# One fixed order of steps for five queues replaced by another in a one-layer hybrid decoder step

**Trace summary.** How to read it: one execution, slowest core, us unless ns; L and a number is a source line. 1 busy time by engine, 2 the same in 40 slices (tenths; PEclk the granted TensorE clock), 3 DMA queues, 4 the chain that set the end, 5 groups by cost and what they waited for, 6 DMA issues and landing times.

```text
span 971.9 us, 24291 instructions
## 1 busy us (share of the span) xinstructions
PE 941.3 (97%) x10428; PEld 708.6 (73%) x10428; DVE 609.0 (63%) x1051; ACT 430.6 (44%) x835; POOL 366.4 (38%) x456
## 2 busy tenths in 40 slices
PE   3999999999999999999999999999999999999997
PEld 3866888766886588766886588857886677857783
DVE  6988886358753774448753675537754576447654
ACT  7966465333552354432642343433643334414423
POOL 1464440376006630267005640268004650067200
PEclk9999999999999999999999999999999999999999
DMA  9900531001310113001310104001220104001101
GB/s 336 383 18 5 183 96 65 1 14 54 69 42 2 44 35 99 1 1 45 79 54 2 44 24 109 2 1 46 66 66 2 45 23 88 1 1 46 66 7 44
DMA packets 41548, 56.08 MB, mean 58 GB/s; under 512 B 27808, under 2 KB 28633, under 8 KB 41433
## 3 DMA queue, kind: packets, MB, share of 16 engines
q1 hardware_dynamic: 41441, 54.53, 18.2%
HBM read 38.46 MB, written 9.86 MB: 50 GB/s over the span
## 4 chain that ended last, share of the span: by engine, by line
PE 69%; DVE 13%; ACT 8%; DMA 4%; issue 3%; POOL 2%; SPq 1%; DVEq 0%; ACTq 0%; POOLq 0%
PE pj L874 33%; PE op L1161 15%; PE pj L893 8%; DVE A L2234 3%; PE sc L964 2%; DVE xres L2127 2%; DMA h<-xres 1%; ACT xres L1534 1%; PE sc L1205 1%; PE op L1205 1%; ACT w_hi L1505 1%; DMA wo_hi<-in_w_units 1%; PE m L1073 1%; DVE wo_lo L2111 1%; PE pj L926 1%
## 5 line engine op out<-in xcount | busy, mean ns | idle before, releaser
L874 PE MATMUL pj<-h,w_hi 128*128 128x256 f16 (+1 forms) x3456 | 382.3, 264 | 0.5 <-ACT VI L1627 0.3
L874 PEld LDWEIGHTS pj<-h,w_hi 128*128 128x128 f16 x3456 | 308.2, 98 | 50.1 <-issue 9.2
L874 PE MATMUL pj<-h,w_lo 128*128 128x256 f16 (+1 forms) x1728 | 208.1, 263 | 0.0
L874 PEld LDWEIGHTS pj<-h,w_lo 128*128 128x128 f16 x1728 | 157.3, 98 | 17.4
L2234 DVE COPY_PREDICATED A<-cu8w,sc 64x384 f32<-64x384 uint8 (+1 forms) x168 | 74.0, 441 | 34.6 <-PE sc L964 31.3
L715 POOL TENSOR_TENSOR G<-B 128x256 f32<-128x256 f32 x17 | 12.2, 720 | 169.5 <-DVE B L2160 159.0
L2224 DVE COPY A<-sc 64x256 f32<-64x256 f32 x28 | 11.8, 421 | 86.6 <-PE sc L964 86.4
L893 PE MATMUL pj<-w_hi,h 128*128 128x512 f16 (+1 forms) x272 | 63.3, 379 | 0.0
L731 POOL TENSOR_TENSOR G<-G,Q 128x256 f32<-128x256 f32 x17 | 14.1, 828 | 113.9 <-ACT K L1485 96.6
L1161 PE MATMUL op<-wo_hi,m_hi 128*128 128x512 f16 x224 | 53.0, 379 | 0.0
L2452 DVE SCALAR_TENSOR_TENSOR X<-X 128x512 f32<-128x512 f32 x32 | 22.1, 692 | 49.2 <-ACT X L1485 46.8
(11 more groups left out here) (358 smaller groups left out, 1656.3 us busy)
## 6 DMA issues: line engine op xcount, KB each, us to landing
xin<-in_x_prompt SPq DMA_DIRECT2D x16, 512.0 KB, 4.4
wo_hi<-in_w_units SPq DMA_DIRECT2D x16, 512.0 KB, 7.4
xres<-in_x_prompt SPq DMA_DIRECT2D x15, 512.0 KB, 3.6
out_y_prompt<-xres SPq DMA_DIRECT2D x14, 512.0 KB, 2.6
wo_lo<-in_w_units SPq DMA_DIRECT2D x12, 512.0 KB, 7.0
xres<-in_w_out SPq DMA_DIRECT2D x8, 256.0 KB, 3.2
gpost<-in_w_out SPq DMA_DIRECT2D x8, 256.0 KB, 3.0
m_hi<-in_x_prompt SPq DMA_DIRECT2D x1, 512.0 KB, 5.4
```

Source lines behind the costliest of these rows:

```text
L874: m = pe.matmul(b[:, j * T:(j + 1) * T], w[:, k, col + 128 * j:col + 128 * j + 128], h[:, k, :], start=(n == 0 and k == 0), stop=(n == 2 a ...
```

**Starting point.**

| what | value |
|---|---|
| time, median of 3 runs | 974.28 us (973.59 to 974.55) |
| span of the profiled execution | 971.9 us |
| TensorE matmuls, busy | 941.3 us (97%) |
| TensorE weight loads, busy | 708.6 us (73%) |
| VectorE / ScalarE / GpSimd, busy | 609.0 / 430.6 / 366.4 us |
| the chain that ended last, by engine | PE 69%, DVE 13%, ACT 8%, DMA 4%, issue 3%, POOL 2% |

**Task.**

```python
def _layer(x, ...):
    h = _rmsnorm(x, norm_pre[l])
    c = _split_cols(h @ w_in[l])            # 14 groups of 256 columns, and a low-rank one of 16
    # A: gated linear attention, 4 heads; decay from the low-rank columns
    log_a = jax.nn.log_sigmoid((c['a_lr'] @ gla_w_a2[l] + gla_b_a[l])) / GATE_NORM
    o_a, s_gla_new = _chunked_gated_linear(heads(q_a), heads(c['a_k']), heads(c['a_v']), heads(log_a), s_gla)
    o_a = _head_rmsnorm(o_a, gla_norm[l]) * jax.nn.silu(c['a_z'])
    # B: short gated convolution
    u_b = c['b_c'] * c['b_v']
    ext_b = jnp.concatenate([s_conv, u_b], axis=1)
    conv = sum(ext_b[:, j:j + T] * conv_w[l, j] for j in range(CONV_W))
    o_b = c['b_b'] * conv * jax.nn.silu(c['b_z'])
    s_conv_new = ext_b[:, T:]
    # C: as A, with its own forget gate (c_f, c_q, c_i, c_z)
    # D: trailing means over 2/4/8/16 positions, one small matrix per channel group (d_v, d_z)
    mix = jnp.concatenate([o_a, o_b, o_c, o_d], axis=-1)
    return x + _rmsnorm(mix @ w_out[l], norm_post[l]), ...
```

**Modification.** The steps themselves, their data and their waits stay; only their order in the five lists differs. In the steady loop three lists drop tests that always hold there. The hunks below are cut: the start on TensorE, ScalarE and VectorE, the end of tile 0 on TensorE, and in the steady tiles the part that feeds `low_rank(i + 1)` and the first scores. The remaining hunks permute the lists in the same way for tiles 0, 1, the steady tiles and NT.

```diff
# SyncE's DMA queue, steady tiles
                 if i < NT:
                     load_x(i + 1, 1)
                 if i < NT and i + 1 >= TURNED:
+                    turn_upper(i + 1, 0)
                     turn_lower(i + 1, 0)
+                    turn_lower(i + 1, 1)
                     turn_upper(i + 1, 1)
-                    turn_lower(i + 1, 1)
# GpSimd, steady tiles
             for i in range(2, NT):
+                key_exponents(i, 0)
                 exponents(i, 0, 0)
+                exponents(i, 0, 1)
                 factors(i, 0, 0)
-                exponents(i, 0, 1)
                 factors(i, 0, 1)
...
-                key_exponents(i, 0)
# TensorE, start
             transpose_x(0, 0)
             low_rank(0)
+            log_alpha(0)
             transpose_x(1, 0)
-            log_alpha(0)
+            proj(0, "a_q")
             transpose_x(1, 1)
-            proj(0, "a_q")
             proj(0, "a_k")
             low_rank(1)
# TensorE, end of tile 0
             proj(0, "b_c")
             proj(0, "b_v")
+            proj(0, "b_z")
             scores(1, 0, 4)
-            proj(0, "b_z")
+            sample_updates(3)
             tails_out(0)
-            sample_updates(3)
             proj(0, "b_b")
# TensorE, steady tiles
                 values_proj(i, 0, (0,))
+                values_proj(i, 1, (0,))
                 values_proj(i, 0, (1,))
-                values_proj(i, 1, (0,))
-                values_proj(i, 1, (1,))
                 scores(i, 0, 1)
                 proj(i, "c_q", (0,))
+                values_proj(i, 1, (1,))
                 proj(i, "c_q", (1,))
...
                 recall(i, 1)
-                if i < NT:
-                    low_rank(i + 1)
-                else:
-                    tails_out(i)
                 proj(i, "b_z", (0,))
+                low_rank(i + 1)
+                proj(i, "b_z", (1,))
+                log_alpha(i + 1)
                 head_sums(i, 1)
-                proj(i, "b_z", (1,))
# ScalarE, start
             upper(0)
+            upper(1)
             low_rank_out(0)
-            upper(1)
-            x_hi(1, 0)
+            x_norm(1, 1)
             upper(2)
             upper(3)
-            x_norm(1, 1)
             alpha_log(0)
             upper(4)
+            x_hi(1, 0)
             upper(5)
+            upper(6)
+            a_query(0)
             x_hi(1, 1)
-            upper(6)
# ScalarE, steady tiles
                 gate_sigmoid(i, "D")
-                if i < NT:
-                    x_norm(i + 1, 0)
-                    x_hi(i + 1, 0)
...
+                gate_in(i, "A")
                 decays(i, 1)
                 mix_hi(i, "D")
-                gate_in(i, "A")
+                x_norm(i + 1, 0)
+                x_hi(i + 1, 0)
# VectorE, start
             x_scale(0, 0)
+            x_scale(1, 0)
             x_lo(0, 0)
-            x_scale(1, 0)
             lower(0)
             lower(1)
-            x_lo(1, 0)
+            x_scale(1, 1)
             lower(2)
             lower(3)
-            x_scale(1, 1)
             alpha_sum(0)
             lower(4)
+            x_lo(1, 0)
             lower(5)
             x_lo(1, 1)
```

More of the change, by code:

```diff
@@ L584, in _ @@
                 load_res(i - 1, 0)
+                store_y(i - 1, 0)
+                load_res(i - 1, 1)
                 if i < NT:
                     load_x(i + 1, 0)
-                store_y(i - 1, 0)
-                load_res(i - 1, 1)
                 store_y(i - 1, 1)
-                if i < NT and i + 1 >= TURNED:
-                    turn_upper(i + 1, 0)
                 if i < NT:
@@ L1267, in _ @@
             proj(1, "a_k", (0,))
+            scores(0, 0, LAST)
             proj(1, "a_k", (1,))
             proj(0, "c_q")
-            scores(0, 0, LAST)
+            transpose_keys(0, 0)
             tails_in()
@@ L1273, in _ @@
             proj(1, "c_f", (1,))
-            transpose_keys(0, 0)
             values_proj(0, 0)
             proj(1, "c_q", (0,))
-            scores(0, 1, LAST)
+            updates(0, 0)
+            attend(0, 0)
             proj(1, "c_q", (1,))
-            proj(0, "d_v")
-            attend(0, 0)
             recall(0, 0, (0,))
@@ L1289, in _ @@
             head_sums(0, 0)
+            values_proj(1, 0, (0,))
+            scores(0, 1, LAST)
             values_proj(1, 0, (1,))
+            pool_product(0)
+            attend(0, 1)
+            proj(0, "a_z")
             scores(1, 0, 0)
-            attend(0, 1)
-            pool_product(0)
+            sample_updates(1)
             recall(0, 1, (0,))
-            proj(0, "a_z")
-            sample_updates(1)
+            recall(0, 1, (1,))
             scores(1, 0, 1)
-            transpose_keys(0, 1)
-            recall(0, 1, (1,))
-            values_proj(1, 1, (0,))
+            proj(0, "c_z")
             scores(1, 0, 2)
-            proj(0, "c_z")
             recall(0, 1, (2,))
             recall(0, 1, (3,))
+            transpose_keys(0, 1)
+            values_proj(1, 1, (0,))
             updates(0, 1)
+            scores(1, 0, 3)
             values_proj(1, 1, (1,))
-            scores(1, 0, 3)
             head_sums(0, 1)
@@ L1321, in _ @@
             proj(1, "d_z", (0,))
+            proj(1, "d_z", (1,))
+            scores(1, 1, 0)
+            updates(1, 0)
             attend(1, 0)
-            updates(1, 0)
-            scores(1, 1, 0)
-            proj(1, "d_z", (1,))
             pool_product(1)
-            recall(1, 0)
             proj(1, "a_z", (0,))
             scores(1, 1, 1)
+            proj(1, "b_c", (0,))
+            recall(1, 0)
             proj(1, "a_z", (1,))
-            proj(1, "b_c", (0,))
             scores(1, 1, 2)
+            proj(1, "b_c", (1,))
             head_sums(1, 0)
-            proj(1, "b_c", (1,))
             scores(1, 1, 3)
@@ L1342, in _ @@
             proj(1, "b_v", (1,))
+            scores(1, 1, LAST)
+            proj(1, "b_b", (0,))
             transpose_x(2, 0)
-            proj(1, "b_b", (0,))
-            scores(1, 1, LAST)
             proj(1, "b_b", (1,))
             proj(1, "b_z", (0,))
+            proj(1, "b_z", (1,))
             transpose_x(2, 1)
-            proj(1, "b_z", (1,))
+            transpose_keys(1, 1)
+            attend(1, 1)
+            updates(1, 1)
             low_rank(2)
-            transpose_keys(1, 1)
+            recall(1, 1)
             log_alpha(2)
-            updates(1, 1)
+            proj(1, "c_z", (1,))
             proj(1, "c_z", (0,))
-            attend(1, 1)
-            recall(1, 1)
-            proj(1, "c_z", (1,))
             head_sums(1, 1)
             for i in range(2, NT):
+                if not (i < NT):
+                    out_section(0, 1)
                 proj(i, "c_f", (0,))
@@ L1366, in _ @@
                 values_proj(i, 0, (0,))
+                if not (i < NT):
+                    tails_out(i)
+                values_proj(i, 1, (0,))
                 values_proj(i, 0, (1,))
-                values_proj(i, 1, (0,))
-                values_proj(i, 1, (1,))
                 scores(i, 0, 1)
                 proj(i, "c_q", (0,))
+                values_proj(i, 1, (1,))
                 proj(i, "c_q", (1,))
                 out_product(i - 1, 0, 0)
+                if not (i < NT):
+                    out_section(0, 0)
                 scores(i, 0, 2)
@@ L1377, in _ @@
                 proj(i, "d_v", (0,))
+                transpose_keys(i, 0)
                 proj(i, "d_v", (1,))
-                transpose_keys(i, 0)
                 out_product(i - 1, 1, 0)
+                transpose_x(i + 1, 0)
+                scores(i, 1, 1)
+                attend(i, 0)
                 out_product(i - 1, 1, 1)
-                attend(i, 0)
                 updates(i, 0)
-                scores(i, 1, 1)
+                proj(i, "d_z", (0,))
                 recall(i, 0)
                 pool_product(i)
-                proj(i, "d_z", (0,))
                 proj(i, "d_z", (1,))
                 scores(i, 1, 2)
+                proj(i, "a_z", (0,))
                 head_sums(i, 0)
-                proj(i, "a_z", (0,))
-                if i < NT:
-                    transpose_x(i + 1, 0)
                 scores(i, 1, LAST)
+                proj(i, "a_z", (1,))
                 proj(i, "b_c", (0,))
-                proj(i, "a_z", (1,))
-                proj(i, "b_c", (1,))
                 transpose_keys(i, 1)
                 proj(i, "b_v", (0,))
+                proj(i, "b_c", (1,))
                 proj(i, "b_v", (1,))
+                proj(i, "b_b", (0,))
                 updates(i, 1)
+                transpose_x(i + 1, 1)
                 attend(i, 1)
-                if i < NT:
-                    transpose_x(i + 1, 1)
-                proj(i, "b_b", (0,))
                 proj(i, "b_b", (1,))
                 recall(i, 1)
-                if i < NT:
-                    low_rank(i + 1)
-                else:
-                    tails_out(i)
```

(261 more changed lines are left out.)

200 lines of the change are left out of this document (86 added, 114 removed).

**Forecast.** The prediction took TensorE to bound the kernel, nearly always at a matmul from 24 us on, so only its waits count. Its terms, -3 + 1.5 - 1 - 0.3 = -2.8 us, gave 971.5 us, range 966.5 to 977 us.

**Effect.** Slower: a run takes 0.56% more time than it did.

| kernel | median of runs | ratio to before, 95% interval |
|---|---|---|
| before | 974.41 us (6 runs) | |
| changed | 980.6 us (977.5 to 981.44, 6 runs) | 1.0056 [1.0045, 1.0067] |

The change makes the kernel 0.56% slower, some 6 us. The profiled execution of the changed kernel took 981.34 us, its span is 979.6 us, 7.7 us more than before.

What follows compares the result with a forecast made beforehand.

Steps and rivals of the forecast that it cites:

- the third: Steady tiles' low_rank wait for DMA transposes (3.1 us in six tiles): it moves 2.6 us later, 1 us saved.
- The first step: End of tile 0: the 1.8 us wait shrinks to 0.7 us, the clock drop probably goes; 3 us saved.
- The second step: Start: VectorE's split of tile 1's first half moves to about 20.5 us, delaying low_rank(1); about 1.5 us lost.
- The strongest way to the other side: Earlier scores or later transposes cost 0.8 us in six steady tiles, clock still drops, start's loss stands: 979 us; slower 0.22.

**Why the prediction was wrong.**

The prediction summed -3 us at the end of tile 0, +1.5 us at the start, -1 us at `low_rank` in the steady tiles and -0.3 us for small waits, and gave 971.5 us with a range of 966.5 to 977 us. Measured were 980.6 us, against 974.41 us before.

**The step that failed is the third, the steady tiles.** It granted that the transposes would go out later, set that against half a projection (2.6 us) by which `low_rank(i + 1)` moved back, and counted 1 us saved. Of the steady tiles 2 to 7, the five from tile 3 on took 7.7 us more instead (562.8 against 555.1 us). With the steady tiles' old order put back alone, the start and the last tile left in the new one, they took 555.3 us, and the kernel 971.79 us (0.9982 of before). So the whole loss, and more, was made in the steady tiles, by two waits of TensorE. Without both, the five tiles took 9.4 us less than in the changed kernel; the old order had 2.8 us of waits there, and the new one without any wait took 1.1 us more than the old one less its own (553.4 against 552.3 us): 9.4 - 2.8 + 1.1 = 7.7 us. The two waits are these:

- *For the DMA transposes.* The new queue issues the first upper transpose behind the load that waits for VectorE's `x_lo`, and the last upper transpose behind the last lower one; in tile 4 they went out 5.6 and 3.9 us later in the tile than before. The second half's `x_norm` had to wait for the first one to land, since it writes the buffer that this one reads. The 2.6 us did not cover it: `low_rank`, released by the last one's landing, started 5.1 us later in that tile, and the waits grew from 3.1 to 5.1 us in six tiles. With the queue's old order of the transposes alone they vanished, the five tiles took 5.1 us less, and the kernel 974.58 us (1.0008).
- *For a PSUM bank, which the prediction did not see at all.* With `x_norm` and `x_hi` of the next tile late on ScalarE and `x_lo` ahead of gate A on VectorE, gate A came late, ScalarE's copy of b_c stood behind it, and b_b, which is written to the bank that held b_c, waited 0.62 us for it in every steady tile. TensorE's new order had its part in this: it asked for the bank 89.80 us into the tile, where b_b had begun at 91.05 us before, while the copy ended at 90.53 us instead of 89.96 us. By these times the late copy would have cost nothing at b_b's old place, and the copy at its old time some 0.2 us at b_b's new one; this is an estimate, no run put TensorE's order back alone. With `x_norm` and `x_hi` earlier on ScalarE alone, which brought the end of the copy to 89.61 us, this wait went, the five tiles took 4.5 us less, and the kernel 973.5 us (1.0). With the queue's old order and the earlier `x_norm` and `x_hi` together the kernel took 970.26 us (0.9967), and no wait was left in the steady tiles.

The reading error is the same in both: the prediction weighed a step by where TensorE takes it and by the first engine that feeds it, and did not carry the delay on through lists in which every later step waits as well. The Trainium skill, page "Perfetto Trace Analysis", section "Tensor Engine Instruction (MATMUL, LD_WEIGHTS)", says that ScalarE, VectorE and GpSimd take their queues strictly in order. The trace agrees: the copy of b_c began at 481.60 us, right behind gate A's last step at 481.06 us, while its b_c had been complete since about 478.8 us, when TensorE began the next projection, and the buffer for the copy was free at 480.18 us, when VectorE ended the mix of D that reads it (479.49 + 0.69). The Trainium skill, page "DMA: Bandwidth & Descriptors", section "Anatomy of one DMA — SWDGE (gpsimd) path", notes that a DMA's semaphore wait is spent on the issuing sequencer. The trace agrees for SyncE's queue: the last upper transpose's source was written by 487.65 us (486.50 + 1.15), yet it went out at 490.33 us, behind the lower transpose that waited for `x_lo`.

**The first step was half right.** That the 1.8 us wait at the end of tile 0 would go held: after the change it is 0, and 0.7 us, as foretold, in the two traces with this start in which the clock stayed up. That the fall of the clock would go with it did not hold: it fell at 78 us instead, to 0.55 and 0.60 of full speed over two stretches of 4 us (for most of them it was at 1.2 GHz, the lower of its two levels). The two kernels that differ from the changed one only in a single edit in the steady tiles kept the full clock there in their profiled executions and reached `log_alpha(2)` at 159.28 and 158.83 us. The changed kernel reached it at 160.72 us, and the kernels with the steady tiles' old order and with both single edits together, in whose profiled executions the clock fell as well, at 160.38 and 161.03 us. So the fall cost 1.1 to 2.2 us net in these traces; the 3 us of the prediction left out what later waits give back (from 86 us to there, 2.3 us of waits in the changed kernel's trace, 4.4 and 3.5 us in the two that kept the clock).

**The second step was right in its mechanism and size:** `low_rank(1)` moved from 24.19 to 25.57 us, 1.4 us, by VectorE's split of tile 1's first half, which moved to 20.36 us. But it was not lost for good: with the old order in the steady tiles, tile 3 begins 0.26 us ahead of before.

**The strongest way to the other side, 979 us by 0.8 us more of waits in each steady tile and a clock that falls once, was near in size** and named one of the two causes, the transposes; the earlier first scores, which it named beside it, never waited. That it came near is in part luck: it counted 0.8 us a tile where the five tiles lost 1.5 us each, and it added the start's loss, of which nothing was left at tile 3 with the old order in the steady tiles. It had a chance of 0.22.

**What to carry to other kernels.**

When lists of steps are permuted on several engines, write down for each wait of the bounding engine the whole chain of its releaser, across all lists, with the slack that it has; a step that moves 3.9 us later in its tile, as `x_norm` of the next tile did on a ScalarE that is busy 44% of the span, costs TensorE time where a PSUM copy or a DMA stands behind it. A wait for a bank has two ends: look at how much earlier the new order asks for it, too. A queue is a list too: a transfer whose data are ready goes out behind one that waits, so issue first what is ready first. In a loop, a wait of half a microsecond that no row of before shows is multiplied by the number of tiles: the one for the bank cost 0.8 us a tile, 4 us in five tiles, against 1.4 us for the later start.

**What the runs showed of the hardware.**

The fall of the granted clock is not tied to one wait. Before, it fell at 94 us behind a stretch in which TensorE was busy 2.21 of 4 us; after, it fell at 78 us behind one with 3.40 of 4 us busy; and in the run with the queue's old order of transposes in the steady tiles, the same instructions up to there and the same 3.40 of 4 us busy, it did not fall (start and end, length, TensorE busy, granted clock, DMA share, GB/s):

```profile
74.00:78.00 4.00, 3.40 (x115) 1.00 0.02 4
78.00:82.00 4.00, 3.75 (x83) 1.00 0.02 4
82.00:86.00 4.00, 4.00 (x55) 1.00 0.00 0
```

With the old order in the steady tiles it fell earlier, within the stretch from 74 to 78 us (0.81). A forecast that removes a wait should therefore not count the clock's recovery as certain.

A listed wait can cost more than its length: with the queue's old order of transposes, a steady tile took 111.47 us with b_b's listed wait of 0.62 us for its bank and, with the copy earlier as well, 110.67 us without it, 0.80 us less.
